# Constant products behind the last sum of each normalisation, and modulation slabs in groups of four

## The edit

Four modulation slabs now share one bank. The two vectors sit once in a wider cleared tile, and each slab's product reads a window of 32 columns shifted by two, so that slab j of a group lands in rows of its own while the others add zeros. One copy, one sum (8 columns instead of 2) and one joining with the bias follow each fourth slab. `keep_warm`, which was there and is used elsewhere, issues constant products of 384 columns into a free bank; it is now also called behind the last sum of each normalisation ahead of large products, and behind the first modulation sum.

```diff
 MOD_FIRST = 4
+MOD_GROUP = 4
...
     act.wait_ge(*g.moment("cleared"))
     for i, n in enumerate(("c", "c_ctx")):
         a = g.vec_at[n]
-        act.activation(g.cs[:, :, i], g.vec[:, a:a + KD], ACT.Silu).then_inc(g.s["act_modulation"], 1)
+        c = g.cs[:, 0:32 * KD].rearrange("p (k x) -> p k x", k=KD)[:, :, 2 * MOD_GROUP - 2 + i]
+        act.activation(c, g.vec[:, a:a + KD], ACT.Silu).then_inc(g.s["act_modulation"], 1)
         g.count("act_modulation", ("silu_c", i))
 
 
     n, w = g.next_weights()
     pe.wait_ge(g.half_in[0][n % RING], 16 * (n // RING + 1))
     pe.wait_ge(g.half_in[1][n % RING], 16 * (n // RING + 1))
-    pe.wait_ge(*g.bank_free("seven"))
-    ps = g.open(("mod rows", l, i), "seven")
+    group, j = i // MOD_GROUP, i % MOD_GROUP
+    if j == 0:
+        pe.wait_ge(*g.bank_free("seven"))
+        g.open(("mod rows", l, group), "seven")
+    ps = g.psum[g.bank_of[("mod rows", l, group)]]
     for half in range(2):
         for c in range(4):
             k = 2 * c + half
-            last = mm(pe, ps[32 * c:32 * c + 32, :], g.cs[:, k, :], w[:, 512 * k:512 * k + 512], half == 0, half == 1)
+            first = 32 * k + 2 * (MOD_GROUP - 1 - j)
+            last = mm(pe, ps[32 * c:32 * c + 32, :], g.cs[:, first:first + 32], w[:, 512 * k:512 * k + 512],
+                      (j, half) == (0, 0), (j, half) == (MOD_GROUP - 1, 1))
     last.then_inc(g.s["pe_modulation"], 1)
     g.count("pe_modulation", ("used", n))
-    g.also("pe_modulation", ("mm", "mod rows", l, i))
-
-
-def mod_sum_pe(g, pe, l, i):
-
-    if (l, i) == (0, 0):
+    if j == MOD_GROUP - 1:
+        g.also("pe_modulation", ("mm", "mod rows", l, group))
+
+
+def mod_sum_pe(g, pe, l, group):
+
+    if (l, group) == (0, 0):
         pe.wait_ge(g.const_in["tab_head"], 16)
-    pe.wait_ge(g.s["act_modulation"], g.at("free", ("mod rows", l, i)))
+    pe.wait_ge(g.s["act_modulation"], g.at("free", ("mod rows", l, group)))
     kind = "six" if l == 0 else "seven"
     pe.wait_ge(*g.bank_free(kind))
-    ps = g.open(("mod", l, i), kind)
-    for j in range(4):
-        last = mm(pe, ps[:, 2 * j:2 * j + 2], g.mod_rows[:, i % 2, P * j:P * j + P], g.tab("mod_rows")[:, 0:2])
+    ps = g.open(("mod", l, group), kind)
+    w = 2 * MOD_GROUP
+    for q in range(4):
+        last = mm(pe, ps[:, w * q:w * q + w], g.mod_rows[:, group % 2, P * q:P * q + P], g.tab("mod_rows")[:, 0:w])
     last.then_inc(g.s["pe_modulation"], 1)
-    g.count("pe_modulation", ("mm", "mod", l, i))
-
-
-def mod_act(g, act, l, i):
-
-    act.wait_ge(g.s["pe_modulation"], g.at("mm", "mod rows", l, i))
-    act.activation(g.mod_rows[:, i % 2, :], g.bank(("mod rows", l, i))[:, :], ACT.Copy).then_inc(g.s["act_modulation"], 1)
-    g.count("act_modulation", ("free", ("mod rows", l, i)))
-
-
-def mod_dve(g, dve, l, i):
-
-    if (l, i) == (0, 0):
-        dve.wait_ge(g.const_in["vec"], 16)
-    dve.wait_ge(g.s["pe_modulation"], g.at("mm", "mod", l, i))
-    a = g.vec_at["b_mod"] + 48 * l + 4 * i
-    ps = g.bank(("mod", l, i))[:, 0:8].rearrange("p (c s) -> p c s", s=2)
-    b = g.vec[:, a:a + 4].unsqueeze(2).broadcast_to((P, 4, 2))
-    dve.tensor_tensor(g.mod[:, l, 4 * i:4 * i + 4, :], ps, b, ALU.add).then_inc(g.s["dve_modulation"], 1)
-    g.count("dve_modulation", ("free", ("mod", l, i)))
+    g.count("pe_modulation", ("mm", "mod", l, group))
+
+
+def mod_act(g, act, l, group):
+
+    act.wait_ge(g.s["pe_modulation"], g.at("mm", "mod rows", l, group))
+    act.activation(g.mod_rows[:, group % 2, :], g.bank(("mod rows", l, group))[:, :], ACT.Copy).then_inc(g.s["act_modulation"], 1)
+    g.count("act_modulation", ("free", ("mod rows", l, group)))
+
+
+def mod_dve(g, dve, l, group):
+
+    dve.wait_ge(g.s["pe_modulation"], g.at("mm", "mod", l, group))
+    first = 4 * MOD_GROUP * group
+    a = g.vec_at["b_mod"] + 48 * l + first
+    ps = g.bank(("mod", l, group))[:, 0:8 * MOD_GROUP].rearrange("p (q j s) -> p q j s", q=4, j=MOD_GROUP)
+    for s in range(2):
+        out = g.mod[:, l, first:first + 4 * MOD_GROUP, s].rearrange("p (j q) -> p q j", j=MOD_GROUP)
+        b = g.vec[:, a:a + 4 * MOD_GROUP].rearrange("p (j q) -> p q j", j=MOD_GROUP)
+        dve.tensor_tensor(out, ps[:, :, :, s], b, ALU.add).then_inc(g.s["dve_modulation"], 1)
+        g.count("dve_modulation", ("free", ("mod", l, group)))
     for n, (name, c) in enumerate((("norm1_g", 8), ("norm2_g", 32))):
-        if 4 * i == c + 4:
+        if group == c // (4 * MOD_GROUP):
             dve.wait_ge(g.s["dve_modulation"], g.so_far("dve_modulation"))
             a = g.vec_at[name] + KD * l
             gain = g.vec[:, a:a + KD].unsqueeze(2).broadcast_to((P, KD, 2))
...
         if l == 0:
             i = MOD_FIRST + IN_ORDER.index(name)
-            if i > MOD_FIRST:
-                mod_sum_pe(g, pe, l, i - 1)
+            if i > MOD_FIRST and ends_group(i - 1):
+                mod_sum_pe(g, pe, l, i // MOD_GROUP - 1)
             mod_pe(g, pe, l, i)
 
 
...
 def out0_pe(g, pe):
...
         sum_pe(g, pe, ("n2", 0), T2, k)
+    keep_warm(g, pe, 9)
...
 def out_pe(g, pe, key, T, early, norm, ...):
     sum_pe(g, pe, norm, T, KD - 1)
+    keep_warm(g, pe, 3 if key == "o" else 5)
...
 def ffn1_pe(g, pe, l, T, norm):
         sum_pe(g, pe, norm, L, KD - 1)
+        keep_warm(g, pe, 6)
         return
...
         sum_pe(g, pe, norm, T, k)
+    keep_warm(g, pe, 9)
...
 def glu_pe(g, pe, key, norm):
...
     sum_pe(g, pe, norm, L, KD - 1)
+    keep_warm(g, pe, 5)
...
     if kind == "act":
         consts_act(g, e, True)
         silu_act(g, e)
+        e.wait_ge(g.const_in["h0"], 16)
+        squares_act(g, e, ("n1", 0), g.hT, T2, None)
         mod_act(g, e, 0, 0)
-        e.wait_ge(g.const_in["h0"], 16)
-        squares_act(g, e, ("n1", 0), g.hT, T2, None, then=lambda: mod_act(g, e, 0, 1))
-        for i in range(2, MOD_FIRST):
-            mod_act(g, e, 0, i)
         consts_act(g, e, False)
     if kind == "pe":
         mod_pe(g, e, 0, 0)
-        mod_sum_pe(g, e, 0, 0)
         mod_pe(g, e, 0, 1)
         for k in range(KD):
             sum_pe(g, e, ("n1", 0), T2, k)
-        mod_sum_pe(g, e, 0, 1)
         for i in range(2, MOD_FIRST):
             mod_pe(g, e, 0, i)
-            mod_sum_pe(g, e, 0, i)
+        mod_sum_pe(g, e, 0, 0)
+        keep_warm(g, e, 6)
     if kind == "dve":
-        mod_dve(g, e, 0, 0)
+        e.wait_ge(g.const_in["vec"], 16)
         a, b = g.vec_at["final_g"], g.vec_at["norm_mix_0_2"]
         e.tensor_tensor(g.two_gains[:, :], g.vec[:, a:a + KD], g.vec[:, b:b + KD], ALU.mult).then_inc(g.s["dve_start"], 1)
         g.count("dve_start", "two gains")
         for k in range(1, KD - 1):
             gather_dve(g, e, ("n1", 0), T2, k)
         rstd_dve(g, e, ("n1", 0), T2)
-        for i in range(1, MOD_FIRST):
-            mod_dve(g, e, 0, i)
+        mod_dve(g, e, 0, 0)
     for l in range(2):
         T = T2 if l == 0 else L
         n1 = ("n1", l)
...
-        g.cs, g.mod, g.gain = g.sb("silu_c", KD, 32), g.sb("modulation", 2, 48, 2), g.sb("gain", 2, 2, KD, 2)
+        g.cs, g.mod, g.gain = g.sb("silu_c", 2 * 32 * KD), g.sb("modulation", 2, 48, 2), g.sb("gain", 2, 2, KD, 2)
```

More of the change, by code:

```diff
@@ L682, in mod_in_retention, with ends_group @@
     return 6 + i // 2 if i % 2 == 0 and i < 12 else None
+def ends_group(i):
+    return i is not None and i % MOD_GROUP == MOD_GROUP - 1
 SQUARES = 4
@@ L1084, in proj_act @@
             g.also("act_projection", ("have", name, l))
-        if l == 0:
-            mod_act(g, act, l, MOD_FIRST + IN_ORDER.index(name))
+        if l == 0 and ends_group(MOD_FIRST + IN_ORDER.index(name)):
+            mod_act(g, act, l, (MOD_FIRST + IN_ORDER.index(name)) // MOD_GROUP)
 def rotate_first_dve(g, dve, l):
@@ L1112, in proj_dve @@
             bias_dve(g, dve, l)
-        if l == 0 and IN_ORDER.index(name) >= 2:
-            mod_dve(g, dve, l, MOD_FIRST - 2 + IN_ORDER.index(name))
+        if l == 0 and IN_ORDER.index(name) >= 2 and ends_group(MOD_FIRST - 2 + IN_ORDER.index(name)):
+            mod_dve(g, dve, l, (MOD_FIRST - 2 + IN_ORDER.index(name)) // MOD_GROUP)
         if name not in ("nak", "rk"):
@@ L1249, in attn_beside_act @@
         powers_act(g, act, l, i)
-    if l == 0 and mod_in_attention(i) is not None:
-        mod_act(g, act, 1, mod_in_attention(i))
+    if l == 0 and ends_group(mod_in_attention(i)):
+        mod_act(g, act, 1, mod_in_attention(i) // MOD_GROUP)
 def attn_mod_pe(g, pe, l, i):
     if l == 0 and i == 0:
-        mod_sum_pe(g, pe, 0, 11)
+        mod_sum_pe(g, pe, 0, 2)
     if l == 0 and mod_in_attention(i) is not None:
         mod_pe(g, pe, 1, mod_in_attention(i))
-    if l == 0 and i and mod_in_attention(i - 1) is not None:
-        mod_sum_pe(g, pe, 1, mod_in_attention(i - 1))
+    if l == 0 and i and ends_group(mod_in_attention(i - 1)):
+        mod_sum_pe(g, pe, 1, mod_in_attention(i - 1) // MOD_GROUP)
 def attn_mod_dve(g, dve, l, i):
-    if l == 0 and i == 0:
-        mod_dve(g, dve, 0, 10)
     if l == 0 and i == 1:
```

(20 more changed lines are left out.)

## What the kernel has to compute

```python
def rmsnorm(t, g):
    tf = t.astype(jnp.float32)
    y = tf * lax.rsqrt(jnp.mean(tf * tf, axis=-1, keepdims=True) + EPS) * g.astype(jnp.float32)
    return y.astype(t.dtype)

def modulate(t, shift, scale):
    return t * (1 + scale) + shift
...
    for l in range(DEPTH):          # first block, DEPTH = 2, w_mod[l] is 1024 x 6144
        mx = jnp.split(silu_c @ w_mod[l] + b_mod[l], 6, axis=-1)
        mc = jnp.split(silu_cc @ w_mod[l] + b_mod[l], 6, axis=-1)
        ax = modulate(rmsnorm(h, norm1_g[l]), mx[0], mx[1])
        ac = modulate(rmsnorm(hc, norm1_g[l]), mc[0], mc[1])
        yx, yc = mixing_layer(ax @ w_in[l], ac @ w_in[l], ...)
        h = h + mx[2] * (yx @ w_out[l])
        h = h + mx[5] * conv_ffn(modulate(rmsnorm(h, norm2_g[l]), mx[3], mx[4]), ...)
...
def even_layer(h, norm_mix, w_in, ...):   # second block, then odd_layer, alike, with moe_swiglu
    u = rmsnorm_2(h, norm_mix)
    proj = u @ w_in
...
    h = h + jnp.concatenate([y_a, y_b], axis=-1) @ w_out
    return h + swiglu(rmsnorm_2(h, norm_ffn), ffn_wg, ffn_wu, ffn_wd)
```

## Where the time went without the edit

| what | value |
|---|---|
| median of 3 runs | 2783.79 us (2780.58 to 2784.04) |
| the profiled execution's own time | 2780.89 us |
| its span in the profile | 2779.1 us |
| PE (TensorE matmul) busy | 2663.9 us, 96% |
| DVE (VectorE) busy | 1818.8 us, 65% |
| ACT (ScalarE) busy | 1458.3 us, 52% |
| mean granted TensorE clock | 0.981 |
| chain that ended last | PE 90%, DVE 5%, ACT 3%, issue 1%, DMA 1% |

### One profiled run, no edit

How to read it: one execution, slowest core, us unless ns; L and a number is a source line. 1 busy time by engine, 2 the same in 40 slices (tenths; PEclk the granted TensorE clock), 3 DMA queues, 4 the chain that set the end, 5 groups by cost and what they waited for, 6 DMA issues and landing times.

```text
span 2779.1 us, 39065 instructions
## 1 busy us (share of the span) xinstructions
PE 2663.9 (96%) x15510; PEld 2246.9 (81%) x15510; DVE 1818.8 (65%) x1912; ACT 1458.3 (52%) x1624; POOL 29.5 (1%) x40
## 2 busy tenths in 40 slices
PE   6999989999898999899999998899999999999999
PEld 4775678888796999877799996788888888888887
DVE  4224675553534786774454544788888888888887
ACT  3226343342325565522244343677777777777776
POOL 0002000000002000000000000000000000000000
PEclk9999999999999999999999999899999999999999
DMA  8456422222230445320144440799999999999996
GB/s 348 166 213 243 152 91 91 91 107 83 105 131 34 187 173 187 118 92 1 37 174 156 171 182 14 270 365 346 365 341 344 372 346 364 348 369 346 357 360 259
DMA packets 84360, 590.45 MB, mean 212 GB/s; under 512 B 9616, under 2 KB 10000, under 8 KB 19472
## 3 DMA queue, kind: packets, MB, share of 16 engines
q1 hardware_dynamic: 82800, 576.79, 55.6%
q10 hardware_dynamic: 1440, 11.93, 1.1%
HBM read 587.63 MB, written 1.05 MB: 212 GB/s over the span
## 4 chain that ended last, share of the span: by engine, by line
PE 90%; DVE 5%; ACT 3%; issue 1%; DMA 1%; DVEq 0%; POOL 0%; ACTq 0%; POOLq 0%; SPq 0%
PE banks L470 24%; PE banks L472 24%; PE banks L471 24%; PE banks L476 16%; PE banks L2894 1%; PE banks L925 1%; DMA hT<-in_h 1%; DVE rstd L830 0%; DVE ring_rounded L545 0%; DVE aT L2288 0%; ACT scratch L1002 0%; DVE activations L1445 0%; DMA ring<-in_stream 0%; ACT scratch L1015 0%; DVE scratch L2075 0%
## 5 line engine op out<-in xcount | busy, mean ns | idle before, releaser
L471 PE MATMUL banks<-ring_rounded,activations_rounded 128*128 128x512 f32 x1344 | 523.2, 389 | 0.0
L471 PE MATMUL banks<-aT_rounded,ring_rounded 128*128 128x256 f32 (+1 forms) x1096 | 355.8, 325 | 0.0
L472 PE MATMUL banks<-aT_rounded,ring_rounded 128*128 128x256 f32 (+2 forms) x1120 | 336.0, 300 | 0.0
L545 DVE TENSOR_TENSOR ring_rounded<-ring,ring_rounded 128x2048 fp32r<-128x2048 f32 (+4 forms) x112 | 225.4, 2018 | 161.2 <-ACT ring_rounded L535 160.3
L471 PEld LDWEIGHTS banks<-ring_rounded,activations_rounded 128*128 128x128 f32 x1344 | 252.7, 188 | 50.2
L3068 DVE TENSOR_TENSOR ring_rounded<-ring,tables_rounded 128x2048 fp32r<-128x2048 f32 x112 | 253.6, 2288 | 24.1 <-ACT tables_rounded L2986 23.4
L3068 DVE TENSOR_TENSOR ring_rounded<-ring,aT_rounded 128x2048 fp32r<-128x2048 f32 x112 | 254.5, 2286 | 14.5 <-ACT aT_rounded L2986 13.6
L2986 ACT ACTIVATE tables_rounded<-ring 128x2048 fp32r<-128x2048 f32 x112 | 215.0, 1920 | 87.6 <-DMA ring<-in_stream 81.6
L535 ACT ACTIVATE ring_rounded<-ring 128x2048 fp32r<-128x2048 f32 (+4 forms) x112 | 188.5, 1690 | 133.0 <-PE banks L472 99.9
L2986 ACT ACTIVATE aT_rounded<-ring 128x2048 fp32r<-128x2048 f32 x112 | 215.0, 1920 | 71.2 <-DMA ring<-in_stream 58.8
L470 PE MATMUL banks<-aT_rounded,ring_rounded 128*128 128x256 f32 (+1 forms) x776 | 235.0, 303 | 16.6 <-DVE aT_rounded L855 12.5
(11 more groups left out here) (353 smaller groups left out, 5534.8 us busy)
## 6 DMA issues: line engine op xcount, KB each, us to landing
ring<-in_stream SPq DMA_DIRECT2D x501, 1024.0 KB, 5.5
ring<-in_stream SPq DMA_DIRECT2D x32, 704.0 KB, 5.1
ring<-in_stream SPq DMA_DIRECT2D x28, 768.0 KB, 6.0
activations<-in_rpb ACTq DMA_DIRECT2D x2, 1536.0 KB, 6.2
ring<-in_stream SPq DMA_DIRECT2D x6, 512.0 KB, 5.0
tables<-in_tab_b ACTq DMA_DIRECT2D x1, 2436.0 KB, 8.8
tables<-in_tab_a ACTq DMA_DIRECT2D x1, 2304.0 KB, 13.1
hT<-in_h ACTq DMA_DIRECT2D x1, 2048.0 KB, 15.8
```

Of the source, the lines that this page charges most:

```text
L471: pe.matmul(out, exact(upper), exact(w_lower), start=False, stop=False)
L472: return pe.matmul(out, exact(lower), exact(w_upper), start=False, stop=stop)
L545: dve.tensor_tensor(exact(w), w, rounded(upper), ALU.subtract).then_inc(g.s["dve_pieces"], 1)
```

## Expected

TensorE was taken to bound the kernel where the change acts. From 2783.8 us, less 12 (turns), 3 (start) and 8 (constant products), plus 1 (overrun), came 2762 us, 8 times in 10 between 2750 and 2777.

## On the chip

The edit saved 1.2% of the run time.

The changed kernel takes 2748.09 us (median of 4 runs, 2744.31 to 2753.27) against 2783.91 us before (median of 4): ratio 0.9875, 95% interval 0.9855 to 0.9894.

A forecast was written before the change was run, and what follows sets the result against it.

The forecast's parts named there:

- TensorE bounds the kernel: Where the change acts, TensorE fills nearly every stretch; what is saved shifts everything behind it, the experts' stage too.
- The turns: Small products summing a modulation slab's rows and turning them to columns: 18 of 24 go, 19.4 us busy, counted 12 us.
- The start: Ahead of the first products, two ScalarE round trips go, each 0.72 us waiting and about 1 us of sum: 3 us.
- The constant products: Behind normalisation sums: seven restarts at some 2 us, 14 us, counted 8 us as VectorE hardly outpaces the slow clock.
- Overrun of the constant products: At the gaps behind the last sums: constant products running past the gap cost about 1 us.
- The way to the other side: At normalisations the clock falls anyway, eight restarts lose 2 us more each, turns bring 12 us: 2788 us; slower 0.04.

## Looking back

### Why the direction was right and the gain larger than forecast

The kernel ended 35.8 us earlier where 22 were forecast. The cause has two parts, shown by taking each alone. Grouping the slabs brings 18.6 us (alone, the kernel took 2763.84 against 2782.40 us). The constant products bring 13.3 us alone (2769.08 us) and 15.8 us on top of grouping, where 7 were forecast (8 less 1 of overrun); this is where most of the miss lies.

- **TensorE bounds the kernel, and what is saved shifts everything behind it.** Right. From the last normalisation to the end, the experts' stage, the distance between the two traces stays at 35 us.
- **The turns: 18 of 24 go, counted at 12 us beside 3 us at the start.** The work was sized right; a wait was left out. With 15 turns put back as constant products that nothing waits for, the kernel took 11.7 us more, or 9.6 us by the traces with a difference at the start taken off. That is 11.6 to 14 us for 18, if the other three cost as much. What the forecast left out is that a turn needs the one bank that a small join on VectorE (DVE) frees. Behind the pool slab that join stood behind the attention bias, 3.35 us of VectorE's work: TensorE waited 3.78 us at 113.83 us, and the products behind it ran at half clock (3.57 us for 1.92). With two such joins moved ahead and no turn removed, the kernel took 2774.13 against 2782.40 us, and in its trace 5.6 us were won ahead of the first normalisation behind the turns, nearly all at this one place. The chain of waits before already showed it: 3.36 us of bias work straight ahead of a turn. The forecast counted a turn for less since in the attention other engines are awaited. There it was right: a wait of 2.22 us for a join at 207.06 us before is one of 2.22 us for ScalarE at 202.51 us after.
- **The start: 3 us.** Too much. Of these, 2 us were the two sums that go, which were among the 18 turns already; the two waits of 0.72 us are left. The first product came from 39.62 to 38.38 us, 1.2 us, and the fourth slab then had to be waited for (1.69 us, DMA). In two kernels with the same start that slab's products ran at half clock, and the first product came at 39.74 and 39.94 us, so even this isn't sure.
- **The constant products: seven restarts at 2 us, 14 us, cut to 8 us since with 256 tokens the vector engine could feed hardly more than the slow clock eats, and 1 us of overrun.** This is the step that failed: the cut for a feeder that doesn't bind. Without the constant products over 256 tokens, and only those, the changed kernel took 2757.57 us, 9.5 us more, so they alone bring more than the 8 us counted for all. A stretch with one such restart took 198.4 us in each of four kernels without constant products there and 195.8 to 195.9 us in each of four with them, 2.5 us, and one with a restart over 512 tokens gained 1.4 us or more. The rows show why. These are PE and DVE before at a restart over 256 tokens, at half clock:

```profile
1590.73 0.55 PE L470 MATMUL banks<-aT_rounded,ring_rounded 128*128 128x256 f32 x1 [3.88 <-DVE aT_rounded L855]
1591.08 0.42 PE L471 MATMUL banks<-aT_rounded,ring_rounded 128*128 128x256 f32 x1
1591.30 0.42 PE L472 MATMUL banks<-aT_rounded,ring_rounded 128*128 128x256 f32 x1
```

```profile
1590.50 0.48 DVE L846 SCALAR_TENSOR_TENSOR aT<-hT,vectors,rstd 128x256 f32<-128x256 f32 x1
...
1591.23 0.48 DVE L846 SCALAR_TENSOR_TENSOR aT<-hT,vectors,rstd 128x256 f32<-128x256 f32 x1
```

  and PE after at the same restart, at full clock:

```profile
1554.68 3.39 PE L477 MATMUL banks<-tables 128*128 128x384 f32 x10
1558.71 0.36 PE L471 MATMUL banks<-aT_rounded,ring_rounded 128*128 128x256 f32 x1 [0.65 <-DVE aT_rounded L870]
1558.91 0.28 PE L472 MATMUL banks<-aT_rounded,ring_rounded 128*128 128x256 f32 x1
1559.03 0.28 PE L473 MATMUL banks<-aT_rounded,ring_rounded 128*128 128x256 f32 x1
```

  VectorE hands over a tile of operands each 0.73 us (1590.50 to 1591.23). TensorE has 12 products for a tile (four outputs in three passes). They start 0.12 us apart at full clock, so 1.4 us a tile, and 0.21 us apart at half clock, so 2.5 us. TensorE is the slower side at either clock, and nearly all that the clock gives back is gained there: behind this restart it waits for VectorE only once more, 0.45 us at 1565.15 us. Rows of before would have told this. The Trainium skill's page "TensorE: Matmul & The Clock Gate", section "What's actually happening", names two states of the clock, 1.2 and 2.4 GHz; the spacing of about 0.21 and 0.12 us, at a granted 0.50 and 1.00, agrees.
- **Overrun of the constant products, 1 us.** None is seen: 1.36 us of the gap at 710.15 us and 0.65 us of the one at 1558.71 us stay idle behind them.
- **The way to the other side, that the clock falls all the same.** It didn't: the six stretches behind the normalisations ahead of large products, granted 0.69 to 0.83 of full speed before, are granted 1.00. It does in part with a third of the constant products (2753.26 us, 5.2 us more). The grouped copy is waited for, as feared, but once (2.25 us at 280.29 us), and grouping brought 18.6 us all the same.

Some of the gain is luck. In the one profiled execution after, the second half of the recurrence in the second block's first layer (1277.88 to 1345.13 us before) took 62.4 us in place of 67.3, as the clock didn't fall in it (before, then after, in the columns window, length, PE busy, granted clock, DMA share, GB/s):

```profile
1278.00:1345.00 67.00, 59.73 (x500) 0.92 0.00 1
```

```profile
1253.00:1315.00 62.00, 54.73 (x504) 1.00 0.01 1
```

With the constant products alone it took 67.2 us again, at 0.92. The order there is the same in every kernel, so this is where the falls of the clock happen to lie. From the start of that stretch to the next reciprocal it is 106.3 us in the changed kernel, 107.9 to 108.0 us in three kernels of the experiments, two of which have none of the new constant products near it, and 111.0 to 111.1 us in the four others. Among these are the kernel before and the one with 15 turns put back, which is the changed kernel from there on. So these 5 us of the 35 in the traces are no gain that the change brings by itself. Such luck would suit the spread of the four runs after (2744.31 to 2753.27 us), but only one of them has a trace, so how much of it is in the median stays open.

### What to carry to other kernels

Before a gain is discounted because another engine feeds the one in question, divide the rows: time for one tile on the feeder, against time for the products on that tile at both clocks. A small instruction that needs a single bank back from another engine can cost its own length plus everything that stands ahead of the release in that engine's order. Moving two such releases ahead was worth some 8 us here by the medians, with nothing removed, and 5.6 us where the trace ties it to the move; one of the two only handed the wait on to another engine. Constant products in a gap cost no time that can be seen here where they ended inside it, and were worth 1.4 to 2.5 us at the restarts that could be read alone. Two small savings need not add up: a clock kept up ahead of a join that comes no earlier only lengthened the wait for it (3.78 to 5.18 us). And before a difference between two traces is given to the change, look for a stretch that differs by luck: a stage of 67 us came out 5 us shorter here.

### What the runs showed of the hardware that was not expected

- The granted clock can stay full behind a gap that the constant products leave mostly open. With a third of them, TensorE idled 3.49 us ahead of the products at 1105.74 us, and the ten microseconds from 1105 were granted 1.00; at the same place before, 4.78 us of idleness went with 0.73. But the length of the gap alone doesn't decide it: in that same trace 2.58 us of idleness ahead of 1371.03 us went with 1.00, and 2.58 us ahead of 1566.87 us with 0.83.

```profile
1105.74 0.36 PE L471 MATMUL banks<-aT_rounded,ring_rounded 128*128 128x256 f32 x1 [3.49 <-DVE aT_rounded L870]
```

- A mean granted clock overstates what the clock costs. With grouping alone it was 0.980 over 2762.3 us, so 55 us short of full; with the constant products too it was 0.990 over 2744.4 us, 27 us short. Of that difference of 28 us the medians show 15.8 us and these two traces 17.9 us. The rest of the half-clock time would have to lie on idleness or on work that isn't waited for; no run separates these. The Trainium skill's page "TensorE: Matmul & The Clock Gate", section "Terms", gives the penalty as the throttled time multiplied by the share of the clock that is withheld; reckoned so, the difference here is 28 us, and 15.8 to 17.9 us were measured.
